# Constant products around the first roundings, and two FFN items split ahead of the squares

## The diff under test

There are 48 constant products at the start instead of 38, six more once the second token tile's high part is written, and six more once the first half of the first key item is rounded. Behind the turning of X, ScalarE and VectorE split as many items as FFN0[2]'s turn allows instead of FFN0[0]'s: eight in all, two more than before, ahead of the squares and of the sum of their halves.

```diff
@@ scalar
-            refill(FFN0[0])
+            refill(FFN0[2])
             for n in range(2):
                 square_half(N_FFN0, n)
             inverse_rms(N_FFN0)
@@ tensor
             def first_keys():
                 pe.wait_ge(warm, 1)
-                keep_warm(38, bank(0))
+                keep_warm(48, bank(0))
+
+                pe.wait_ge(hh_done, 2)
+                keep_warm(6, bank(0))
+                pe.wait_ge(first_hi, 1)
+                keep_warm(6, bank(0))
                 for a, k in FIRST:
                     pe.wait_ge(hl_done, k + 1)
```

## The program it belongs to

```python
def reference(x, ...):                       # x (1, 512, 1024), D_FF 2816, 16 heads of 64
    for i in range(2):
        h = rmsnorm(x, mix_norm[i])
        x = x + (stick_breaking_attention(h, ...) if i == 0 else multiscale_pool_mixer(h, ...))
        h = rmsnorm(x, ffn_norm[i])
        gate, up = split(h @ w_gu[i])
        x = x + (silu(gate) * up) @ w_down[i]
    return x
```

## Baseline

| | before |
|---|---|
| device time, median of two runs | 349.09 us (348.59 and 349.6) |
| profiled execution, its own time | 349.21 us |
| its span on the slowest core (core 7) | 347.3 us |
| spans of cores 0 to 7 | 346.8, 345.4, 347.1, 346.0, 345.5, 345.5, 346.9, 347.3 us |
| mean granted TensorE clock of cores 0 to 7 | 0.903, 0.907, 0.902, 0.906, 0.907, 0.907, 0.902, 0.902 |
| busy share: TensorE, VectorE, ScalarE | 97%, 54%, 53% |
| `lo` of one item (VectorE L792) | mean 1,220 ns, x67 |
| `hi` of one item (ScalarE L544) | mean 1,053 ns, x67 |

### Profiler output for the unedited kernel

One profiled execution on the slowest core, in us unless ns is written; L12 is line 12 of the kernel. 1 busy time (PEld: TensorE's weight loads), 2 busy tenths in 40 slices (PEclk: granted clock), 3 DMA queues, 4 the chain that ended last, 5 costly groups with the idle time before them and its releaser, 6 DMA issues.

```text
span 347.3 us, 4455 instructions; the slowest of 8 cores (345.4 to 347.3 us)
## 1 busy us (share of the span) xinstructions
PE 336.0 (97%) x1639; PEld 230.8 (66%) x1639; DVE 188.4 (54%) x281; ACT 182.5 (53%) x292; POOL 4.2 (1%) x18
## 2 busy tenths in 40 slices
PE   6799999999999999999998999999999899999995
PEld 5587778888888989888765666666666643333331
DVE  0879842453496424348668999999996320001000
ACT  3788643564576525258459978878885113001100
POOL 3000000000000000100000000000000000000000
PEclk9898888888888888888889999999999989999999
DMA  7999999512381065499999999999999999999971
GB/s 171 319 309 358 320 335 334 174 60 64 126 235 61 0 159 182 123 266 348 327 336 288 360 325 344 336 313 327 338 338 336 295 343 332 348 323 318 320 260 30
DMA packets 26036, 91.03 MB, mean 262 GB/s; under 512 B 3224, under 2 KB 3584, under 8 KB 26016
## 3 DMA queue, kind: packets, MB, share of 16 engines
q1 hardware_dynamic: 25856, 90.63, 80.9%
q10 hardware_dynamic: 160, 0.13, 0.1%
HBM read 90.48 MB, written 0.26 MB: 261 GB/s over the span
## 4 chain that ended last, share of the span: by engine, by line
PE 92%; DVE 2%; DMA 2%; ACT 2%; issue 0%; SPq 0%; DVEq 0%; ACTq 0%
PE PS L1047 21%; PE PS L1049 20%; PE PS L1048 20%; PE PS L1334 10%; PE PS L1373 5%; PE PS L1188 3%; PE PS L1159 3%; DMA XT<-in_x_t 2%; PE PS L1172 1%; PE PS L1174 1%; PE PS L1355 1%; DVE RAW_LOW L792 1%; PE PS L1290 1%; PE PS L1043 1%; PE PS L1101 1%; PE PS L1310 1%
## 5 line engine op out<-in xcount | busy, mean ns | idle before, releaser
L792 DVE TENSOR_TENSOR RAW_LOW<-RAW,HIGH_LOW 128x1024 fp32r<-128x1024 f32 x67 | 79.9, 1220 | 23.5 <-ACT HIGH_LOW L544 23.1
L544 ACT ACTIVATE HIGH_LOW<-RAW 128x1024 fp32r<-128x1024 f32 x67 | 68.5, 1053 | 16.1 <-PE PS L1049 12.9
L1047 PE MATMUL PS<-HIGH_LOW,HT 128*80 128x512 f32 x88 | 35.6, 405 | 1.1 <-DVE RAW_LOW L792 1.1
L1049 PE MATMUL PS<-HIGH_LOW,HT 128*80 128x512 f32 x88 | 34.6, 393 | 0.0
L1047 PE MATMUL PS<-TOKENS,HIGH_LOW 128*128 128x512 f32 x64 | 28.0, 437 | 3.9 <-DVE RAW_LOW L801 3.9
L1047 PE MATMUL PS<-HIGH_LOW,TOKENS 128*128 128x512 f32 x64 | 27.9, 436 | 0.0
L1049 PE MATMUL PS<-TOKENS,RAW_LOW 128*128 128x512 f32 x64 | 27.9, 435 | 0.0
L1048 PE MATMUL PS<-TOKENS,HIGH_LOW 128*128 128x512 f32 x64 | 27.9, 435 | 0.0
L1049 PE MATMUL PS<-HIGH_LOW,TOKENS 128*128 128x512 f32 x64 | 27.7, 433 | 0.0
L1048 PE MATMUL PS<-RAW_LOW,TOKENS 128*128 128x512 f32 x64 | 27.7, 433 | 0.0
L1028 DVE SCALAR_TENSOR_TENSOR F<-PS,RT,S 128x256 f32<-128x256 f32 (+1 forms) x6 | 2.8, 461 | 39.0 <-ACT S L772 39.0
(11 more groups left out here) (200 smaller groups left out, 584.2 us busy)
## 6 DMA issues: line engine op xcount, KB each, us to landing
RAW<-in_weights SPq DMA_DIRECT2D x112, 512.0 KB, 15.0
TOKEN<-in_weights SPq DMA_DIRECT2D x25, 512.0 KB, 10.9
VALUE<-in_weights SPq DMA_DIRECT2D x12, 512.0 KB, 12.2
KEY<-in_weights SPq DMA_DIRECT2D x9, 512.0 KB, 10.0
HIGH<-in_weights SPq DMA_DIRECT2D x6, 512.0 KB, 18.0
XT<-in_x_t SPq DMA_DIRECT2D x4, 512.0 KB, 9.8
TOKEN<-in_weights SPq DMA_DIRECT2D x4, 256.0 KB, 17.0
XOT<-in_x_q_t SPq DMA_DIRECT2D x1, 320.0 KB, 14.9
```

The costliest lines, as they stand in the source:

```text
L544: nc.scalar.activation(high(name), raw(name), ACT.Copy).then_inc(w_hi, 1)
L792: nc.vector.tensor_tensor(low(name), raw(name), high(name).bitcast(F32), ALU.subtract).then_inc(w_lo, 1)
L1047: nc.tensor.matmul(out_, lh, rh, start=start, stop=False)
L1049: return nc.tensor.matmul(out_, ll, rh, start=False, stop=stop)
```

## Timing with the edit

The kernel now needs 5.5% less time.

| | before | changed |
|---|---|---|
| device time, median | 349.14 us (10 runs, 347.15 to 349.6) | 329.39 us (11 runs, 328.59 to 372.32) |
| ratio of the times | | 0.9445, 95% interval 0.9414 to 0.9476 |
| profiled execution, its own time | 349.21 us | 328.94 us |
| its span on the slowest core | 347.3 us | 327.0 us (core 3) |
| mean granted TensorE clock, cores 0 to 7 | 0.902 to 0.907 | 1.000, 0.997, 1.000, 0.993, then 1.000 four times |

The kernel became 5.55% faster where 0.3% was forecast.

A forecast was written before the change was run, and what follows sets the result against it. The prediction took TensorE, 97% busy, to bound nearly the whole span. From 349.1 us it took 1.0 us for the start and 0.2 us for FFN 0, giving 347.9 us, range 346.8 to 349.3.

The forecast's parts named there:

- The 0.81 clock that follows: Start: the slower TensorE clock from 21.4 us may begin sooner in the work, taking 0.3 us off the gain.
- hold the clock up over the gap: Start: clock stays at 1.00, nine key products near 0.23 instead of 0.43 us, saving 1.8 us at most.
- The idle ahead of the keys: Start: TensorE's idle of 3.88 us until 11.04 us, most of it to be filled by the added constant products.
- each group of six constant products: Start, behind the roundings: each six take 0.64 us, about what the VectorE half behind them takes, and delay nothing.
- caught up with the roundings: Start: faster key products catch up with the roundings they need, leaving about 1.3 of at most 1.8 us saved.
- the wait for the seventh item: FFN 0: TensorE's wait of 1.13 us goes, as the item split ahead of the squares is there at about 185.4.
- ScalarE would idle 0.7 us for the sum behind the eighth item: FFN 0: SSUM queues behind VectorE's low part of that item, so ScalarE idles some 0.7 us instead of 0.33.
- TensorE would then be short by 0.6 us at the ninth: FFN 0: the ninth item's low part ends at 189.6 us, while TensorE wants it at 189.0.
- only 0.2 us of the 1.13 would be kept: FFN 0: ScalarE and VectorE do the same work in another order, so about 0.2 us of TensorE's wait is saved.
- the sum of the small terms: Whole kernel: 1.0 us saved at the start and 0.2 us at FFN 0, off 349.1 us.

## Looking back

### Why the prediction was wrong

The prediction was 347.9 us with a range of 346.8 to 349.3; measured were 329.4 us.

**The main cause.** In all ten runs of the kernel before of that comparison the time was that of a run in which cores work at 0.81 of the clock from some 21 to 181 us (the 0.81 stage below; the profiled execution shows it on all eight cores), and in nine of eleven runs of the changed kernel that stage did not come. In its 70 us from 30 to 100 TensorE made 349 products at clock 1.00, where it had made 294 at 0.81. FFN 0 began at 156.15 us instead of 176.74, 20.6 us sooner, and the rest took as long as before (170.9 and 170.6 us). With the constant products taken away altogether, one execution had both kinds of cores in it: 324.6 to 329.1 us at full clock, 345.1 to 347.8 us with the stage. And on a chip where it came in some runs only, the kernel before itself took 329.1 to 332.1 us in the 15 of 30 runs in which no pair of cores was slowed. The 0.81 stage, and not the idle time that the change fills, is the 20 us.

**The step that failed** was the one that took the 0.81 clock as fixed: "The 0.81 clock that follows (from 21.4 us) may begin sooner in the work: take off 0.3." The prediction saw a long stretch at 0.81 on every core, asked only whether it would move by a microsecond, and put no price on its staying away. Its absence was worth 20.6 us in the profiled pair, where the sum had only these 0.3 us for the stage, and as a loss. From the trace of the kernel before that price was to be had. Its core 7, just ahead of the stage and just inside it:

```profile
20.68 0.39 PE L1049 MATMUL PS<-TOKENS,RAW_LOW 128*128 128x512 f32 x1
20.91 0.39 PE L1047 MATMUL PS<-TOKENS,HIGH_LOW 128*128 128x512 f32 x1
...
22.13 0.43 PE L1049 MATMUL PS<-TOKENS,RAW_LOW 128*128 128x512 f32 x1
22.39 0.43 PE L1047 MATMUL PS<-TOKENS,HIGH_LOW 128*128 128x512 f32 x1
```

One product of 512 columns takes 0.26 us at 0.81 and 0.23 us at 1.00, 12% less, and over 160 us that is 19 us. The range, 2.5 us wide, had no room for it, and a gain of over 2% was given a chance of 0.02.

**Does the change keep the stage away?** In part this is shown. Variants of both kernels were run on two chips, called X and Y here. These are the runs in which a pair of cores had a mean clock under 0.93, by what stands ahead of the key products; in brackets the runs in which any pair was slowed, those near 0.955 (340 us) counted too:

| ahead of the key products | chip X | chip Y |
|---|---|---|
| nothing | 7 of 7 (7) | |
| 38 products at 4.2 us | | 6 of 12 (6) |
| 38 at 1.26 us (kernel before, also with only its FFN part changed) | 15 of 38 (18) | 2 of 23 (2) |
| 38 at 1.26 us and the two groups of six | | 1 of 12 (1) |
| 48, without the two groups of six | 1 of 10 (2) | |
| 48 and the two groups of six | 0 of 11 (6) | |

On chip X the share falls from 7 of 7 by 15 of 38 to 1 of 21 as the products become more; by an exact test the last two differ so much by chance once in 200. In the first comparison it was 10 of 10 (by the times) and 2 of 11 (once in 4,500). But with the new start on chip X, 48 and the two sixes, six of 11 runs had a pair near 0.955 and took about 340 us. If those are counted, 48 products leave 8 slowed runs of 21 against 18 of 38, no difference beyond chance. So on chip X the new start made the full stage rare, but it is not shown that it made undisturbed runs more frequent.

Places differ as much as the kernels: 38 products gave the stage in 10 of 10 runs of the first comparison, in 15 of 38 on X and in 2 of 23 on Y. So how much faster the change is depends on the chip and on luck: 20 us where the kernel before always has the stage, 0 to 2 us where it has not, and on chip X in between, as slowed runs of the changed kernel took 340 us there and those of the kernel before mostly 348 or more.

How the products do it is open. It was forecast that they would hold the clock up over the gap. They did (no key product of the profiled execution ran at 0.50), but that isn't what keeps 0.81 away: with TensorE of the changed kernel held idle for 6.17 us between key products all eight cores of the profiled execution fell to 0.50 and were back at 1.00 by 30 us, and 3 of 5 runs had no stage; and with the 38 products begun 2.9 us later, right ahead of the keys, so that no key product ran at 0.50, the stage came in 6 of 12 runs against 2 of 23. What fits the shares of the full stage is that more constant products, or an earlier first one, make it rarer; which of the two was not separated, and no run shows what in the chip asks for it.

The Trainium skill, TensorE: Matmul & The Clock Gate, section "Seeing it yourself", tells of a peak-current limiter that takes a whole die to 13/16 of the clock once a third core on it runs dense matmuls, and holds it while the load lasts. The level agrees with the 0.81 of these rows. Its hold does not: the two traces that have the stage show it on twelve cores, for 159 to 161 us on each by the granted clock in steps of 0.5 us, whether it began at 19.5 or at 23.2 us, and it ended under unbroken load. Core 7 before, where the starts go from 0.27 to 0.23 us apart between products of the same kind:

```profile
180.48 0.43 PE L1048 MATMUL PS<-RAW_LOW,HT 128*80 128x512 f32 x1
180.75 0.41 PE L1049 MATMUL PS<-HIGH_LOW,HT 128*80 128x512 f32 x1
181.00 0.39 PE L1047 MATMUL PS<-HIGH_LOW,HT 128*80 128x512 f32 x1
181.23 0.39 PE L1048 MATMUL PS<-RAW_LOW,HT 128*80 128x512 f32 x1
```

That all cores of a die under dense load come under it does not agree either: with all eight cores at the same work 12 of 17 runs of the changed kernel kept 0.98 or more on every core, and where the clock went down it went down for pairs of cores, in one execution for one of the two pairs of each die. By these runs it is a stage that may come, not one to be counted on.

**What came out as forecast.** The idle ahead of the keys shrank from 3.88 to 0.21 us on core 7, and from 2.47 us to gaps of 0.51 and 0.76 us on core 3. It was forecast that each group of six constant products would take 0.64 us and delay nothing; each took 0.81 us, and the first key product came 0.2 us behind its rounding on core 3. The keys then caught up with the roundings (0.30 us at 14.68 us). At FFN 0 it was forecast that the wait for the seventh item (1.13 us) would go, that ScalarE would idle 0.7 us for the sum behind the eighth item, and that TensorE would then be short by 0.6 us at the ninth: measured 0.71 and 0.65 us. The forecast that only 0.2 us of the 1.13 would be kept is in line with the kernel in which only the earlier splitting at FFN 0 was changed: 1.0015 (0.9953 to 1.0077) of the time before at equal clock. For both parts together 1.2 us of 349 were forecast, a ratio of 0.9966; at equal clock the changed kernel measured 0.9944 (0.9888 to 1.0000). So the sum of the small terms is not contradicted, though intervals this wide say little about 1.2 us, and it covered a sixteenth of the outcome. That its terms were near at FFN 0 is no merit of the total.

### What to carry to other kernels

When a profile shows the clock below full for a long stretch, put that stretch into the forecast as a state that may not come again: price it from one instruction at both levels, and give it a chance of its own. Before crediting an edit with such a gain, time both kernels on another chip, compare core by core at equal clock, and count every kind of slowed run, not the longest stage alone. Constant products right at the start of a kernel are cheap where TensorE would idle, and here they went with fewer of the full stages. One comparison on one chip (6 of 12 against 2 of 23) speaks for beginning them early.

### What the runs showed of the hardware that was not expected

- The 0.81 stage belongs to pairs of cores: in the run without constant products cores 2 to 5 had 0.907 to 0.912 and cores 0, 1, 6 and 7 had 0.994 to 1.000; in all records the two cores of a pair went together.
- It has a set length: 159 to 161 us on all twelve cores whose trace shows it, with the start and the end shifted together. By the mean clocks there are other sizes, of which there is no trace: pairs near 0.955 (about 338 us, 12 us lost instead of 20), near 0.87 (352 to 360 us) and near 0.82 (370 to 372 us). If the level is 0.81 there too, an estimate from these means is a stage of some 80 us, of some 240 us, and over nearly the whole span.
- It differs by chip: with the same kernel before 14 of 30 runs on one and 2 of 23 on another.
- The granted clock of a profile can read 1.00 from the start although TensorE works at half speed: without constant products the row of core 0 for 11 to 12 us says 1.00, while its products of 512 columns start 0.43 us apart, as they do at 0.50 elsewhere. Read the spacing of the products beside it.

```profile
10.82 0.63 PE L1048 MATMUL PS<-TOKENS,HIGH_LOW 128*128 128x512 f32 x1
11.25 0.63 PE L1049 MATMUL PS<-TOKENS,RAW_LOW 128*128 128x512 f32 x1
```

```profile
11.00:12.00 1.00, 1.00 (x4) 0.81 (x3) 0.42 (x1) 1.00 (x2) 0.00 (x0) 1.00 1.25 397
```
